# Mixture-of-experts stage: expert blocks of 1024, 1024 and 768 columns, gate and up weights in separate units

## The diff under test

An expert's hidden columns are cut into blocks of 1024, 1024 and 768 in place of eleven of 256. Gate and up weights lie in units of their own, in rows of 4 KB (3 KB or parts of it in the last block). An expert still takes 33 units. The hidden block is turned eight or six tiles at a time, the order of work is gate 0, up 0, gate 1, up 1, down 0, gate 2, up 2, down 1, down 2, and the experts are written out one after the other instead of looped. The matmuls of the 768-wide block have 512 or 256 columns. The cut diff (the arguments of `gather`, `back` and the like lose the loop variable and are left out):

```diff
--- before.py
+++ after.py
...
-    U_PLE1 = U_MOE + E * FU
-    ple1_units = [("out", (A["ple_w_gate"][1],), i, 0) for i in range(KD // 2)]
+    WIDTHS = (1024, 1024, 768)
+    EB = len(WIDTHS)
+    assert sum(WIDTHS) == F
+    part_units = []
+    for e in range(E):
+        for kind, b in (("gate", 0), ("up", 0), ("gate", 1), ("up", 1), ("down", 0), ("gate", 2), ("up", 2), ("down", 1),
+                        ("down", 2)):
+            part_units.append((e, kind, b, len(units)))
+            for i in range(WIDTHS[b] // 256):
+                if kind == "down":
+                    units.append(("down", (A["fe_w_down"][0, e],), 4 * b + i, 0))
+                else:
+                    units.append(("wide", (A["fe_w_" + kind][0, e],), b, i))
+    U_PART = {(e, kind, b): u for e, kind, b, u in part_units}
+    EU = (len(units) - U_MOE) // E
+    U_PLE1 = len(units)
+    units += [("out", (A["ple_w_gate"][1],), i, 0) for i in range(KD // 2)]
...
+    UNIT = 2048
+    def wide_segments(b, i):
+        w = WIDTHS[b]
+        out = []
+        at_ = UNIT * i
+        while at_ < UNIT * (i + 1):
+            k, c0 = divmod(at_, w)
+            c1 = min(w, c0 + UNIT * (i + 1) - at_)
+            out.append((k, c0, c1, at_ - UNIT * i))
+            at_ += c1 - c0
+        return out
...
+        e_sg = at("expert_silu", O_PH, [P, 1024])
+        e_hidden = at("expert_hidden", O_PH + 4 * KB, [P, 1024])
+        e_hTh = at("expert_hiddenT_hi", O_PH + 8 * KB, [P, 8, P], F32R)
+        e_hTl = at("expert_hiddenT_lo", O_PH + 12 * KB, [P, 8, P], F32R)
...
+            if kind == "wide":
+                w = tensors[0]
+                parts = []
+                for k, c0, c1, at_ in wide_segments(i, h):
+                    parts.append((lambda r, a0=at_, n=c1 - c0: r[:, a0:a0 + n],
+                                  w[k * P:(k + 1) * P, 1024 * i + c0:1024 * i + c1]))
+                return parts
...
-                load(slot_m, expert_unit(0, m))
-            with sp.Fori(0, E - 1) as e:
-                for j in range(SLOTS, SLOTS + FU):
-                    sp.wait_ge(unit_used, e * FU + (U_MOE + j - SLOTS + 1))
-                    load(moe_slot(j), expert_unit(e + 1 if j >= FU else e, j % FU))
-            for j in range(SLOTS, FU):
-                sp.wait_ge(unit_used, (E - 1) * FU + U_MOE + j - SLOTS + 1)
-                load(moe_slot(j), expert_unit(E - 1, j))
-            for i, unit in enumerate(ple1_units):
-                sp.wait_ge(unit_used, U_PLE1 + i - SLOTS + 1)
-                load(slot_of(U_PLE1 + i), unit)
+                load(slot_m, units[U_MOE + m])
+            for u in range(U_MOE + SLOTS, len(units)):
+                sp.wait_ge(unit_used, u - SLOTS + 1)
+                load(slot_of(u), units[u])
...
+                def silu(e, b):
+                    nb = EB * e + b
+                    act.wait_ge(unit_used, U_PART[e, "gate", b] + WIDTHS[b] // 256)
+                    if nb:
+                        act.wait_ge(e_hid, 2 * nb)
+                    for h, w in enumerate((CW, WIDTHS[b] - CW)):
+                        a.activation(e_sg[:, h * CW:h * CW + w], ps[h][:, 0:w], ACT.Silu).then_inc(e_silu, 1)
...
+                for e in range(E):
+                    u0 = U_MOE + e * EU
+                    if e:
+                        y_hi(e - 1)
+                    split_hi(u0 + 6)
+                    silu(e, 0)
+                    split_hi(u0 + 14)
+                    hidden_hi(e, 0, 6)
+                    silu(e, 1)
+                    split_hi(u0 + 18)
+                    act.wait_ge(e_pickT_mm, e + 1)
+                    a.copy(pickT[:].rearrange("p t s -> p (t s)"), ps[6][:, 0:T]).then_inc(e_pickT, 1)
+                    split_hi(u0 + 25)
+                    hidden_hi(e, 1, 6)
+                    silu(e, 2)
+                    split_hi(u0 + 32)
+                    hidden_hi(e, 2, 2)
+                    if e < E - 1:
+                        gathered_hi(e + 1)
+                    split_hi(u0 + 35)
...
+                for e in range(E):
+                    u0 = U_MOE + e * EU
+                    if e:
+                        y_lo(e - 1)
+                    split_lo(u0 + 6)
+                    if e:
+                        add_back(e - 1, 0)
+                    split_lo(u0 + 10)
+                    times_up(e, 0)
+                    if e:
+                        add_back(e - 1, 1)
+                    split_lo(u0 + 14)
+                    hidden_lo(e, 0, 6)
+                    split_lo(u0 + 18)
+                    times_up(e, 1)
+                    dve.wait_ge(e_pickT, e + 1)
+                    d.tensor_copy(c_slot[:], ps[6][:, T:T + 1]).then_inc(e_pickT_c, 1)
+                    if e < E - 1:
+                        pick_tokens(e + 1)
+                    split_lo(u0 + 25)
+                    hidden_lo(e, 1, 6)
+                    split_lo(u0 + 28)
+                    times_up(e, 2)
+                    split_lo(u0 + 32)
+                    hidden_lo(e, 2, 2)
+                    if e < E - 1:
+                        gathered_lo(e + 1)
+                    split_lo(u0 + 35)
...
-                def blocks(e, o, span, more):
-                    def unit(j, half):
-                        pe.wait_ge(lo_ready, e * (2 * FU) + (2 * (o * FU + U_MOE + j) + half + 1))
-                        return whi[:, (U_MOE + j) % HIS, :], wlo[:, moe_slot(j), :]
-                    for b in span:
-                        if b < NB:
-                            for hf in range(2):
-                                for kk in range(4):
-                                    if kk % 2 == 0:
-                                        wh, wl = unit(gu_pos[b] + hf, kk // 2)
-                                    k = 4 * hf + kk
-                                    if b == 0 and k % 4 == 0:
-                                        pe.wait_ge(e_xg_lo, e * 2 + (o * 2 + k // 4 + 1))
-                                    ins = mm3(ps[b % 2][:], xgh[:, k, :], xgl[:, k, :], wh[:, kk * CW:(kk + 1) * CW],
-                                              wl[:, kk * CW:(kk + 1) * CW], start=k == 0, stop=k == 7)
-                                ins.then_inc(unit_used, 1)
-                        if b == NB and more:
-                            gather(e, o + 1)
-                        if 1 <= b <= NB:
-                            pe.wait_ge(e_hid, e * NB + (o * NB + b))
-                            if b > 1:
-                                pe.wait_ge(e_hidT_lo, e * NB + (o * NB + b - 1))
-                            for j in range(2):
-                                ins = m.transpose(ps[2][:, j * P:(j + 1) * P], hid[:, (b - 1) % 2, 0, j * P:(j + 1) * P], ident[:])
+                def expand(e, kind, b):
+                    u0, nb = U_PART[e, kind, b], EB * e + b
+                    b0 = 0 if kind == "gate" else 2
+                    if nb:
+                        if kind == "gate":
+                            pe.wait_ge(e_silu, 2 * nb)
+                        else:
+                            pe.wait_ge(e_hid, 2 * nb)
+                            pe.wait_ge(e_hidT_lo, 2 * nb - (2 if b else 0))
+                    for i in range(WIDTHS[b] // 256):
+                        u, asked = u0 + i, 0
+                        for k, c0, c1, at_ in wide_segments(b, i):
+                            if kind == "gate" and b == 0 and k % 4 == 0:
+                                pe.wait_ge(e_xg_lo, 2 * e + k // 4 + 1)
+                            for p0, p1 in ((c0, min(c1, CW)), (max(c0, CW), c1)):
+                                if p1 <= p0:
+                                    continue
+                                w0, w1 = at_ + p0 - c0, at_ + p1 - c0
+                                if (w1 - 1) // 1024 >= asked:
+                                    asked = (w1 - 1) // 1024 + 1
+                                    pe.wait_ge(lo_ready, 2 * u + asked)
+                                h = p0 // CW
+                                ins = mm3(ps[b0 + h][:, p0 - h * CW:p1 - h * CW], xgh[:, k, :], xgl[:, k, :], hi(u)[:, w0:w1],
+                                          lo(u)[:, w0:w1], start=k == 0, stop=k == KD - 1, skip_group_check=True)
+                        ins.then_inc(unit_used, 1)
+                def turn_hidden(e, b, b0):
+                    nb = EB * e + b
+                    pe.wait_ge(e_hid, 2 * nb + 2)
+                    if b == 0 and e:
+                        pe.wait_ge(e_added, 4 * e)
+                    if b == 1:
+                        pe.wait_ge(e_pickT, e + 1)
+                        pe.wait_ge(e_pickT_c, e + 1)
+                    n = WIDTHS[b] // P
+                    for j in range(n):
+                        ins = m.transpose(ps[b0 + j // 4][:, (j % 4) * P:(j % 4 + 1) * P], e_hidden[:, j * P:(j + 1) * P], ident[:])
+                        if j in (3, n - 1):
                             ins.then_inc(e_hid_turned, 1)
...
+                def down(e, b):
```

(184 more changed lines are left out.)

27 lines of the change are left out of this document (11 added, 16 removed).

## The program it belongs to

```python
D_MODEL, SEQ, D_FF, N_EXPERTS, TOP_K = 1024, 256, 2816, 8, 2

def swiglu(h, w_gate, w_up, w_down):
    return (jax.nn.silu(h @ w_gate) * (h @ w_up)) @ w_down

def moe_swiglu(h, router, w_gate, w_up, w_down):
    logits = (h @ router).astype(jnp.float32)
    top_v, top_i = lax.top_k(logits, TOP_K)
    probs = jax.nn.softmax(top_v, axis=-1)
    combine = jnp.sum(jax.nn.one_hot(top_i, N_EXPERTS, dtype=jnp.float32) * probs[..., None], axis=-2)
    out = jnp.zeros_like(h)
    for e in range(N_EXPERTS):
        out = out + combine[..., e:e + 1] * swiglu(h, w_gate[e], w_up[e], w_down[e])
    return out

# reference: gMLP mixer, dense swiglu, embedding; then mLSTM mixer, moe_swiglu, embedding; final norm
```

## Where the time went without the edit

| | before |
|---|---|
| median of 3 runs (range) | 1451.78 us (1451.75 to 1452.15) |
| the profiled execution, its own time | 1452.01 us |
| the profiled execution, its span | 1450.3 us |
| TensorE busy in the span | 1409.0 us (97%) |
| VectorE busy | 1156.1 us (80%) |
| ScalarE busy | 896.7 us (62%) |
| chain that ended last, share on TensorE | 91% |
| TensorE busy, 800 to 1300 us | 100 us in each 100 us |
| VectorE and ScalarE busy, 900 to 1000 us | 90.42 and 75.57 us |
| DMA rate, 900 to 1000 us, and busy share of the queues | 350 GB/s, 1.03 |
| mean granted clock of TensorE | 0.99 |

### One profiled run, no edit

One profiled execution on the slowest core, in us unless ns is written; L12 is line 12 of the kernel. 1 busy time (PEld: TensorE's weight loads), 2 busy tenths in 40 slices (PEclk: granted clock), 3 DMA queues, 4 the chain that ended last, 5 costly groups with the idle time before them and its releaser, 6 DMA issues.

```text
span 1450.3 us, 21024 instructions
## 1 busy us (share of the span) xinstructions
PE 1409.0 (97%) x7161; PEld 1192.1 (82%) x7161; DVE 1156.1 (80%) x1520; ACT 896.7 (62%) x1179; POOL 47.9 (3%) x75
## 2 busy tenths in 40 slices
PE   8999999999899999999999999999999999999986
PEld 7998778887799977888888888888888888888865
DVE  6667656645776578799899899898998998989985
ACT  6344444434544454577777777777777777767763
POOL 2100100000041000000000000000000000000000
PEclk9999999999999999899999999999999999999999
DMA  9845755555343224699999999999999999999931
GB/s 354 260 146 169 206 184 192 176 200 175 124 145 112 103 74 163 232 301 374 342 350 368 336 351 366 332 359 342 345 368 337 349 365 337 351 365 332 365 134 44
DMA packets 265609, 381.79 MB, mean 263 GB/s; under 512 B 11888, under 2 KB 215088, under 8 KB 265296
## 3 DMA queue, kind: packets, MB, share of 16 engines
q1 hardware_dynamic: 263040, 373.34, 76.0%
q0 software_dynamic: 1776, 5.84, 1.5%
q10 hardware_dynamic: 736, 1.84, 0.4%
HBM read 379.93 MB, written 1.05 MB: 263 GB/s over the span
## 4 chain that ended last, share of the span: by engine, by line
PE 91%; DVE 6%; ACT 2%; issue 1%; DMA 0%; DVEq 0%; ACTq 0%
PE bank L1577 27%; PE bank L1579 27%; PE bank L1578 27%; PE bank L1996 2%; PE bank L2044 1%; DVE weights_lo L982 1%; PE bank L1844 1%; PE bank L1919 1%; PE bank L2017 1%; DVE hT_lo L1043 1%; PE bank L2018 1%; PE bank L1831 1%; PE bank L1730 0%; PE bank L1834 0%; PE bank L1610 0%
## 5 line engine op out<-in xcount | busy, mean ns | idle before, releaser
L1474 DVE TENSOR_TENSOR weights_lo<-raw_weights,weights_hi 128x1024 fp32r<-128x1024 f32 x526 | 615.5, 1219 | 36.3 <-ACT weights_hi L900 32.0
L900 ACT CAST weights_hi<-raw_weights 128x1024 fp32r<-128x1024 f32 x526 | 525.8, 1053 | 97.3 <-PE bank L1579 96.7
L1577 PE MATMUL bank<-weights_hi,gathered_hi 128*128 128x512 f32 x704 | 274.4, 390 | 0.9 <-DVE weights_lo L982 0.9
L1579 PE MATMUL bank<-weights_lo,gathered_hi 128*128 128x512 f32 x704 | 275.1, 391 | 0.0
L1578 PE MATMUL bank<-weights_hi,gathered_lo 128*128 128x512 f32 x704 | 274.2, 390 | 0.0
L982 DVE TENSOR_TENSOR weights_lo<-raw_weights,weights_hi 128x1024 fp32r<-128x1024 f32 x182 | 215.2, 1230 | 35.3 <-ACT weights_hi L626 34.7
L626 ACT CAST weights_hi<-raw_weights 128x1024 fp32r<-128x1024 f32 x182 | 181.2, 1053 | 60.8 <-PE bank L1579 54.1
L1577 PE MATMUL bank<-weights_hi,hiddenT_hi 128*128 128x512 f32 x440 | 180.5, 410 | 0.0
L1579 PE MATMUL bank<-weights_lo,hiddenT_hi 128*128 128x512 f32 x440 | 172.8, 393 | 0.0
L1578 PE MATMUL bank<-weights_hi,hiddenT_lo 128*128 128x512 f32 x440 | 171.3, 389 | 0.0
L1577 PEld LDWEIGHTS bank<-weights_hi,gathered_hi 128*128 128x128 f32 x704 | 132.2, 188 | 29.2 <-DVE weights_lo L982 1.5
(11 more groups left out here) (293 smaller groups left out, 1666.6 us busy)
## 6 DMA issues: line engine op xcount, KB each, us to landing
raw_weights<-in_fe_w_gate SPq DMA_DIRECT2D x176, 512.0 KB, 4.8
raw_weights<-in_fe_w_up SPq DMA_DIRECT2D x176, 512.0 KB, 5.8
raw_weights<-in_fe_w_down SPq DMA_DIRECT2D x176, 512.0 KB, 4.9
raw_weights<-in_ga_w_in SPq DMA_DIRECT2D x32, 512.0 KB, 10.6
raw_weights<-in_mb_w_in SPq DMA_DIRECT2D x32, 512.0 KB, 4.4
raw_weights<-in_fd_w_gate SPq DMA_DIRECT2D x22, 512.0 KB, 4.0
raw_weights<-in_fd_w_up SPq DMA_DIRECT2D x22, 512.0 KB, 5.0
raw_weights<-in_fd_w_down SPq DMA_DIRECT2D x22, 512.0 KB, 4.2
```

The source lines that it names most:

```text
L900: a.copy(whi[:, (U_MOE + j) % HIS, half], raw[:, s, half]).then_inc(hi_ready, 1)
L1474: d.tensor_tensor(wlo[:, s, half], raw[:, s, half], whi[:, (U_MOE + j) % HIS, half].bitcast(F32), ALU.subtract).then_inc(lo_ready, 1)
L1577: m.matmul(o, sh, mh, start=start, stop=False, **kw)
L1579: return m.matmul(o, sh, ml, start=False, stop=stop, **kw)
```

## Expected

The prediction took TensorE to bound the expert stage. It summed 1451.8 + 3.2 (narrow matmuls) + 1.3 (last turn) - 1 (batched turns) = 1455.3 us, and predicted 1455 us, range 1449 to 1461.

## On the chip

The edit hardly moved the run time (+0.17%).

| | before | after |
|---|---|---|
| median us (18 runs each) | 1451.86 | 1454.52 |
| range us | 1450.6 to 1454.0 | 1453.71 to 1456.14 |
| ratio to before, 95% interval | | 1.0017 (1.001 to 1.0024) |
| profiled execution, its time | 1452.01 | 1453.82 |

A forecast was written before the change was run, and what follows sets the result against it.

The forecast's parts named there:

- Wider rows of the loads bring nothing: Weight loads in the expert stage: wider rows speed up something no engine waits for, so they gain no time.
- The narrow matmuls: Gate and up passes of the 768-wide block: 256-column matmuls add 0.2 us a pass, 16 passes, 3.2 us.
- Turning eight tiles at once saves little: Transposes of hidden tiles, still 22 to an expert: batching saves at most some tenths of a us per expert, 1 us summed.
- The last expert's final turn costs 1.3 us more: After the last expert's final turn, no gather hides the copy and split of hidden tiles: about 1.3 us added.
- The coarse blocks do not stall the weight splits: Longer silu, product and split pieces between weight splits should be covered by the three-unit ring, 5.4 us ahead.
- Loop ends cost nothing: Loop over the experts: its ends cost TensorE nothing visible, so writing the experts out returns nothing.
- the strongest way to the other side: Three switches for eleven at 0.1 us each, plus loop ends, give back 6 us and more: 1447 us (faster: 0.2).

## Afterwards

### Why the prediction was right, and where a step of it missed

Forecast was a slowdown to 1455 us, range 1449 to 1461; measured were 1454.52 us against 1451.86 us, ratio 1.0017 (1.001 to 1.0024). The direction was right and the time lies in the range. The chances fitted less well: the largest, 0.45, lay on slower by over 0.2%, while the measured 0.17% falls under "within 0.2%", which had 0.35.

**The main cause.** The expert stage is bound by TensorE, whose matmuls follow each other without a wait, and the change cut some of them shorter. In the last block of an expert, 768 columns wide, each row needs 512 + 256 columns, and one row in eight, which the edge of a weight unit cuts, needs 256 + 256 + 256. That is 60 matmuls of 256 columns per expert where there were none. With this block run in matmuls of 512 columns alone, and all else as in the changed kernel, an expert fell from 99.24 to 98.76 us, below the 98.86 us of the kernel before. The cost of the narrow matmuls is 0.48 us per expert, 3.8 us in eight. The rest of the change gives back 0.10 us per expert, 0.8 us in eight. The net is 0.38 us per expert, 3.0 us in all.

**Wider rows of the loads bring nothing: right.** The forecast rested on ScalarE and VectorE waiting for TensorE's use of units and never for a load. The packets fell from 265,609 to 139,690 and the rate in the stage stayed at 350 GB/s, because TensorE's pace sets it. With gate and up rows of the two wide blocks put back to 1 KB, an expert took the same 99.24 us. The Trainium skill, DMA: Bandwidth & Descriptors, in its Specifications, puts the smallest transfer for line rate at 512 B; by that rule rows of 1 KB are long enough already. The trace agrees as far as it goes: with rows of 1 KB the stage ran at 350 GB/s with no engine waiting for a load, though TensorE's pace asks for no more. The queues were busier for it, at a share of 1.02 in place of 0.96 with the wide rows. One reading under this step was wrong without harm: VectorE was said to wait only for ScalarE, but between 800 and 1300 us of the kernel before it also waited 8.5 us for TensorE, to add results back.

**The narrow matmuls: right mechanism, somewhat too small.** The forecast took 0.226 us for a matmul of 512 columns and 0.120 us for one of 256, and got 0.4 us per expert, 3.2 us in all; without its rounding these figures give 0.42 us and 3.4 us. Measured were 0.48 us and 3.8 us. With 0.2277 us for one of 512 columns, one of 256 comes to about 0.122 us in the mixed passes.

The Trainium skill, TensorE: Matmul & The Clock Gate, under "Wait — 56ns, not 53.3ns?", describes a fixed cost of about 2.5 ns for each matmul that only shows at the full clock. A cost for each matmul was found here too, but of another size, and whether it is the same cost is not shown: in this kernel, at a granted clock of 1.00 and with a fresh stationary tile for each matmul, cutting each matmul of the second 1024-wide block in two cost 12 ns apiece (a pass of 48 took 11.51 us in place of 10.93 us). By the page's 2.5 ns the 768-wide blocks would have cost 30 extra matmuls per expert x 2.5 ns = 0.08 us, an estimate that the measured 0.48 us replaces. At 12 ns the 30 come to 0.36 us. The other 0.12 us, which makes it 16 ns for each extra matmul, was seen only in passes where the lengths alternate; its cause was not tested apart and stays open.

**Turning eight tiles at once saves little: right in size, but not measured alone.** Forecast was 1 us in all. Everything but the narrow matmuls gave back 0.8 us, and no run put back the turns by themselves. By the stretches of one expert it is 0.06 us less in turns and down matmuls, 0.12 us more in gate and up matmuls, some of which now follow a turn, and 0.17 us less in gather and scatter; that is the 0.10 us, to rounding. Per tile the traces show hardly any saving. Two tiles were turned in 0.14 us and the down unit behind them took 2.83 us, where a quarter of an undisturbed down pass (10.99 us) is 2.75 us: 0.11 us a tile. Eight are turned in 0.79 us and the pass behind them takes 10.99 in place of 10.93 us: 0.11 us a tile again.

**The last expert's final turn costs 1.3 us more: wrong.** This is the step that missed. The forecast said that without a gather to hide behind, TensorE would wait for the copy and split of the last hidden tiles, and charged that to the change. The wait is there, but the kernel before had the same one in another place. The last turn of the last expert in the kernel before, then in the kernel after:

```profile
1401.25 0.41 PE L2044 MATMUL bank<-ident,hidden 128*128 128x128 f32 x2 [1.26 <-DVE hiddenT_lo L1487]
```

```profile
1397.95 0.82 PE L2075 MATMUL bank<-ident,expert_hidden 128*128 128x128 f32 x6
...
1400.04 0.47 PE L1591 MATMUL bank<-weights_hi,expert_hiddenT_hi 128*128 128x512 f32 x1 [1.27 <-DVE expert_hiddenT_lo L1496]
```

TensorE stood idle 1.26 us ahead of the last turn before the change, as the bank to turn into was not yet free, and 1.27 us behind the last turn after it. So the last expert lost no more than the others. ScalarE's instructions that take out the results of the seventh and eighth experts, before and after:

```profile
1310.47 1.27 ACT L889 ACTIVATE y_hi<-bank,slot_weight 128x512 fp32r<-128x512 f32 x2 [0.37 <-PE bank L1579]
1407.21 1.26 ACT L889 ACTIVATE y_hi<-bank,slot_weight 128x512 fp32r<-128x512 f32 x2 [0.70 <-PE bank L1579]
```

```profile
1311.39 1.27 ACT L910 ACTIVATE y_hi<-bank,slot_weight 128x512 fp32r<-128x512 f32 x2 [0.69 <-PE bank L1593]
1408.57 1.27 ACT L910 ACTIVATE y_hi<-bank,slot_weight 128x512 fp32r<-128x512 f32 x2 [0.69 <-PE bank L1593]
```

The last expert took 96.74 us before and takes 97.18 us after, 0.44 us more, against 0.38 us for a middle one: the term of 1.3 us measured under 0.1 us. A wait in the new order counts only by what it is longer than the wait that the old order had. Without this term and with the measured sizes the sum is +3.8 - 0.8 = +3.0 us; the missed 1.3 us and the 0.6 us too little for the narrow matmuls partly made up for each other.

**The coarse blocks do not stall the weight splits: right.** TensorE had no wait between 800 and 1300 us, with silu, product and hidden split in instructions of 0.4 to 0.7 us, two in a row, in place of single ones of 0.4 us. A ring of three units, some 5.4 us ahead, was enough.

**Loop ends cost nothing: right, and the strongest way to the other side falls.** That way was a cost of 0.1 us for each switch between turns and matmuls, plus a cost of the loop's ends. With nothing changed but the experts written out, an expert took 98.86 us, as in the loop. An expert now has three switches in place of eleven, and all that came back is 0.10 us, about 0.01 us for each of the eight, which is too little to outweigh 0.48 us.

### What to carry to other kernels

Where TensorE is the bound and never waits, count its matmuls as well as their columns: every column count that isn't a multiple of the full 512, and every row that the edge of a buffer cuts, adds matmuls at a cost each, here 12 to 16 ns. Wider DMA rows, larger pieces for the helper engines and a loop written out bought nothing here, as TensorE had waited for none of them. And a wait that the new order shows has to be looked up in the old order before it is charged to the change.

### What the runs showed of the hardware

The rest of the program, which the change doesn't touch, moved more between executions than the change did inside the experts. From the result of the first expert to that of the eighth the kernel before took 1407.21 - 717.31 = 689.90 us, after 692.62 us; outside this stretch the two profiled executions spent 1450.3 - 689.90 = 760.4 us and 1452.1 - 692.62 = 759.5 us, and the run with the second block in narrow matmuls 763.6 us. Part of it is the clock that TensorE was granted in the middle of the program, where it often waits for other engines. The stretches of 350 to 400 and 450 to 500 us in the kernel before and in the kernel after (busy us of each engine, granted clock, DMA share, GB/s):

```profile
350.00:400.00 50.00, 44.74 (x236) 38.48 (x235) 35.75 (x69) 24.89 (x38) 3.31 (x4) 0.93 0.44 142
450.00:500.00 50.00, 48.78 (x373) 46.98 (x372) 29.19 (x54) 22.24 (x29) 0.00 (x0) 0.97 0.32 107
```

```profile
350.00:400.00 50.00, 44.08 (x254) 38.03 (x253) 36.27 (x69) 24.89 (x38) 3.81 (x5) 1.00 0.45 149
450.00:500.00 50.00, 48.78 (x378) 46.60 (x377) 30.22 (x58) 22.37 (x30) 0.00 (x0) 1.00 0.32 106
```

The kernel before was granted 0.93 and 0.97 there and the kernel after 1.00, so TensorE ran at 1.2 in place of 2.4 GHz for a part of these slices. Its first expert matmul started at 618.74 us against 617.01 us, 1.7 us later, which is why the two profiled executions differ by 1.8 us and not by the 3.0 us of the experts. For a change of 0.2%, the length of one repeated stage in a single trace told more than the medians: it agreed between the middle experts of a trace to 0.02 us.
